# An expert tile built on chip from a stationary 0/1 matrix, with reordered broadcasts, norm stages and modulation loads

## The edit

1. The first slot tile: the 0/1 matrix is the stationary operand and the token rows stream through in halves of 512 columns; the rows are copied out by ScalarE and VectorE and turned by eight transposes. Before, each block of the token rows was stationary and the 0/1 matrix streamed, which gave the turned tile at once.
2. In the routing, the main slot and the 0/1 matrix come ahead of the overflow operations; the slot index for the scatters comes after both.
3. The broadcasts of the next layer's modulation rows run ahead of the overflow branch.
4. Modulation loads: a unit is now half the rows and all 1024 columns of a quantity (pieces of 4 KB, not 2 KB); a pair of units gives a pair of rows, over two banks; three bias buffers, not two.
5. In layer 0, the second pass's norm stages come one attention item later, and its squares two.

```diff
-        NORM_AT = [[(1, 0, 3), (4, 1, 0), (5, 1, 1), (7, 1, 2), (10, 1, 3)],
+        NORM_IN_AT = 4
+        NORM_AT = [[(1, 0, 3), (5, 1, 0), (6, 1, 1), (8, 1, 2), (11, 1, 3)],
...
-                    src = dram["ada_w"][l].rearrange("(p k) n -> p k n", k=KD)[:, :, col:col + 512]
+                    src = dram["ada_w"][l].rearrange("(p k) n -> p k n", k=KD)[:, 4 * half:4 * half + 4, col0:col0 + D]
                     b = ada_at(l, a, j)
-                    if b >= 2:
-                        sp.wait_ge(s_ada_rows, b - 1)
+                    if b >= 3:
+                        sp.wait_ge(s_ada_rows, b - 2)
...
-                for step in range(2):
+                ks = u % 2
+                if n - ks > 0:
+                    pe.wait_ge(s_ada_rows, n - ks)
+                for half in range(2):
                     for strip in range(4):
-                        k = 2 * strip + step
-                        last = T.matmul(ps[32 * strip:32 * strip + 32, 6 if a and u < 4 else n % 2, :], c_pad[:, k, :], w[:, k, :],
-                                        start=(step == 0), stop=(step == 1),
+                        last = T.matmul(ps[32 * strip:32 * strip + 32, (6 if a and u < 4 else 0) + half, :], c_pad[:, 4 * ks + strip, :],
+                                        w[:, strip, half * 512:(half + 1) * 512], start=(ks == 0), stop=(ks == 1),
...
                     for t in range(NQ[l]):
                         pe.wait_ge(s_one_hot, before(l, NQ) + t + 1)
-                        h = h2[:, t, :].rearrange("q (p k) -> q k p", k=KD)
-                        for k in range(KD):
-                            last = T.matmul(ps[:, 6 + k // 4, tok(k % 4)], h[:, k, :], one_hot[:, t, :],
-                                            start=(t == 0 and k % 4 == 0), stop=(t == NQ[l] - 1 and k % 4 == 3))
...
+                        for c in range(2):
+                            last = T.matmul(ps[:, 6 + c, :], one_hot[:, t, :], h2[:, t, c * 512:(c + 1) * 512],
+                                            start=(t == 0), stop=(t == NQ[l] - 1))
...
+                    pe.wait_ge(s_first_rows, 2 * (l + 1))
+                    h = first_rows.rearrange("q (p k) -> q k p", k=KD)
+                    for k in range(KD):
+                        last = T.transpose(ps[:, 6 + k // 4, tok(k % 4)], h[:, k, :], ident[:, :])
...
+                if l + 1 < DEPTH:
+                    for u in range(4):
+                        broadcast(l + 1, 0, u)
                 over = pe.value_load(flags[0:1, 4:5], min_val=0, max_val=1)
...
                 pe.wait_ge(s_over_sb, 5 * sum(OVER_BLOCKS[:l + 1]))
-                if l + 1 < DEPTH:
-                    for u in range(4):
-                        broadcast(l + 1, 0, u)
...
-            def rows(l, a, u):
+            def rows(l, a, second):
+                if second % 2 == 0:
+                    return
+                for u in (second - 1, second):
...
+                for t in range(n):
+                    V.scalar_tensor_tensor(out=one_hot[:, t, :], in0=slot_ids, scalar=near[:, n + t:n + t + 1],
+                                           in1=one_hot[:, t, :], op0=ALU.is_equal, op1=ALU.add).then_inc(s_one_hot, 1)
+
                 count = ps[:, 5, 96:96 + N_EXPERTS]
...
+                chain(V.tensor_tensor(own, masks_at, twice(over.rearrange("p t e -> p (t e)")), ALU.mult))
+                chain(V.tensor_reduce(far, own.rearrange("p j (t e) -> p (j t) e", t=n), AX_X, ALU.add))
+                chain(V.tensor_tensor(picked, near, far, ALU.add))
                 V.tensor_copy(slot_of[:, :, 0:n], picked.rearrange("p (j t) -> p j t", j=2)).then_inc(s_gates, 1)
```

More of the change, by code:

```diff
@@ L157, in build @@
         gates = sb("gates", [P, 2, NT])
-        ada_bias = sb("ada_bias", [P, 2, 512])
+        ada_bias = sb("ada_bias", [P, 3, 512])
         gate_rows = sb("gate_rows", [P, 2, 2, 512])
@@ L217, in build @@
         heT_buf = work1[:, 2 * D:2 * D + 512].rearrange("p (b n) -> p b n", b=2)
+        first_rows = work2[:, 0:D]
         h2T = work2[:, 0:2 * D].rearrange("p (b k n) -> p b k n", b=2, k=KD)
@@ L279, in build @@
         s_wslot = [sem(f"s_wslot{j}") for j in range(N_WSLOT)]
-        s_bias = [sem(f"s_bias{j}") for j in range(2)]
+        s_bias = [sem(f"s_bias{j}") for j in range(3)]
         s_normw = sem("s_normw")
@@ L365, in build @@
         s_one_hot = sem("s_one_hot")
+        s_first_ps = sem("s_first_ps")
+        s_first_rows = sem("s_first_rows")
         s_rank_ps = sem("s_rank_ps")
@@ L493, in load_unit @@
                     q, half = MOD_UNITS[j]
-                    col = (a * 3 + (1, 0, 2)[q]) * D + half * 512
-                    src = dram["ada_w"][l].rearrange("(p k) n -> p k n", k=KD)[:, :, col:col + 512]
+                    col0 = (a * 3 + (1, 0, 2)[q]) * D
+                    col = col0 + half * 512
+                    src = dram["ada_w"][l].rearrange("(p k) n -> p k n", k=KD)[:, 4 * half:4 * half + 4, col0:col0 + D]
                     b = ada_at(l, a, j)
-                    if b >= 2:
-                        sp.wait_ge(s_ada_rows, b - 1)
+                    if b >= 3:
+                        sp.wait_ge(s_ada_rows, b - 2)
                     elif b == 0:
                         sp.wait_ge(s_bias_zero, 1)
-                    sp.dma_start(ada_bias[0:2, b % 2, :],
-                                 dram["ada_b"][l:l + 1, col:col + 512].to_broadcast([2, 512])).then_inc(s_bias[b % 2], 16)
+                    sp.dma_start(ada_bias[0:2, b % 3, :],
+                                 dram["ada_b"][l:l + 1, col:col + 512].to_broadcast([2, 512])).then_inc(s_bias[b % 3], 16)
                 elif u[0] == "in":
@@ L507, in load_unit @@
                     src = dram["w_out"][l].rearrange("(k p) n -> p k n", p=P)[:, :, u[2] * 512:u[2] * 512 + 512]
-                sp.dma_start(unit_view(n), src).then_inc(s_wslot[slot], 16)
+                dst = wring[:, slot, :].rearrange("p (k n) -> p k n", k=4) if u[0] == "ada" else unit_view(n)
+                sp.dma_start(dst, src).then_inc(s_wslot[slot], 16)
             def load_norm_w(l, a):
@@ L684, in modulate @@
                 w_wait(pe, unit_at[("ada", l, a, u)])
[L685 to L689, removed]
-                for step in range(2):
+                w = wring[:, slot_at[unit_at[("ada", l, a, u)]][0], :].rearrange("p (k n) -> p k n", k=4)
+                ks = u % 2
+                if n - ks > 0:
+                    pe.wait_ge(s_ada_rows, n - ks)
+                for half in range(2):
                     for strip in range(4):
-                        k = 2 * strip + step
-                        last = T.matmul(ps[32 * strip:32 * strip + 32, 6 if a and u < 4 else n % 2, :], c_pad[:, k, :], w[:, k, :],
-                                        start=(step == 0), stop=(step == 1),
+                        last = T.matmul(ps[32 * strip:32 * strip + 32, (6 if a and u < 4 else 0) + half, :], c_pad[:, 4 * ks + strip, :],
+                                        w[:, strip, half * 512:(half + 1) * 512], start=(ks == 0), stop=(ks == 1),
                                         tile_position=(0, 32 * strip))
@@ L1057, in route @@
                 upto = chosen[:, N_EXPERTS * n:2 * N_EXPERTS * n]
-                T.matmul(ps[:, 5, 96:96 + N_EXPERTS], ones_mean[:, :], upto[:, tok16(n - 1)], start=True, stop=True).then_inc(s_count_ps, 1)
                 T.matmul(ps[:, 4, 64 + N_EXPERTS:64 + N_EXPERTS * n], ones_mean[:, :], upto[:, 0:N_EXPERTS * (n - 1)],
                          start=False, stop=True).then_inc(s_rank_ps, 1)
+                T.matmul(ps[:, 5, 96:96 + N_EXPERTS], ones_mean[:, :], upto[:, tok16(n - 1)], start=True, stop=True).then_inc(s_count_ps, 1)
             def experts(l):
@@ L1078, in first_tile @@
                         pe.wait_ge(s_one_hot, before(l, NQ) + t + 1)
-                        h = h2[:, t, :].rearrange("q (p k) -> q k p", k=KD)
-                        for k in range(KD):
-                            last = T.matmul(ps[:, 6 + k // 4, tok(k % 4)], h[:, k, :], one_hot[:, t, :],
-                                            start=(t == 0 and k % 4 == 0), stop=(t == NQ[l] - 1 and k % 4 == 3))
-                            if t == NQ[l] - 1 and k % 4 == 3:
-                                last.then_inc(s_turned_ps[0], 1)
+                        for c in range(2):
+                            last = T.matmul(ps[:, 6 + c, :], one_hot[:, t, :], h2[:, t, c * 512:(c + 1) * 512],
+                                            start=(t == 0), stop=(t == NQ[l] - 1))
+                            if t == NQ[l] - 1:
+                                last.then_inc(s_first_ps, 1)
+                    pe.wait_ge(s_first_rows, 2 * (l + 1))
+                    h = first_rows.rearrange("q (p k) -> q k p", k=KD)
+                    for k in range(KD):
+                        last = T.transpose(ps[:, 6 + k // 4, tok(k % 4)], h[:, k, :], ident[:, :])
+                        if k % 4 == 3:
```

(53 more changed lines are left out.)

## What the kernel has to compute

```python
for l in range(DEPTH):
    mod_l = silu_c @ ada_w[l] + ada_b[l]          # 6 x 1024 columns: shift, scale, gate, twice
    mod_c = silu_cc @ ada_w[l] + ada_b[l]
    h_l, h_c = modulate(rmsnorm(x, norm1_w[l]), sh1, sc1), ...
    o_c, o_l = mixing_sublayer(h_c, h_l, ...)
    x = x + g1 * o_l
    x = x + g2 * grouped_moe(modulate(rmsnorm(x, norm2_w[l]), sh2, sc2), ...)
    # the context stream likewise, in layer 0 only

def grouped_moe(h, ...):
    aff = sigmoid(t @ router_w)                   # choose the best group of 4 experts, then 2 in it
    for e in range(N_EXPERTS):
        he = silu(t @ w_gate[e]) * (t @ w_up[e])
        out = out + gates[:, e:e + 1] * (he @ w_down[e])
```

## Where the time went without the edit

| | before |
|---|---|
| median of three runs | 1113.15 us |
| the profiled execution, its span | 1109.58 us, 1107.8 us |
| TensorE matmuls busy | 949.3 us, 86% |
| VectorE, ScalarE, GpSimd busy | 33%, 20%, 10% |
| mean DMA rate | 221 GB/s |
| TensorE on the chain that ended last | 70% |

### Its profile

How to read it: one execution, slowest core, us unless ns; L and a number is a source line. 1 busy time by engine, 2 the same in 40 slices (tenths; PEclk the granted TensorE clock), 3 DMA queues, 4 the chain that set the end, 5 groups by cost and what they waited for, 6 DMA issues and landing times.

```text
span 1107.8 us, 10951 instructions
## 1 busy us (share of the span) xinstructions
PE 949.3 (86%) x4142; PEld 474.5 (43%) x4142; DVE 364.5 (33%) x756; ACT 220.4 (20%) x470; POOL 107.9 (10%) x196
## 2 busy tenths in 40 slices
PE   3899999877888997899998979999868886998883
PEld 0455555444343346533333326765533454333221
DVE  1510178246652225121111127019245233111012
ACT  0210112335431012001111113132443121010011
POOL 1100000104310002100000021010004002000001
PEclk9899999878999996999999989999868988999997
DMA  8922579100572539578999672327008648689983
GB/s 313 381 78 76 186 286 406 46 1 1 198 278 95 186 135 398 211 244 308 358 360 412 230 284 77 129 66 264 14 0 297 254 173 321 228 305 356 417 348 133
DMA packets 84418, 245.16 MB, mean 221 GB/s; under 512 B 6736, under 2 KB 17616, under 8 KB 80000
## 3 DMA queue, kind: packets, MB, share of 16 engines
q1 hardware_dynamic: 72688, 203.21, 49.7%
q0 software_dynamic: 7776, 28.32, 6.8%
q10 hardware_dynamic: 3888, 12.72, 2.9%
HBM read 212.25 MB, written 31.98 MB: 220 GB/s over the span
## 4 chain that ended last, share of the span: by engine, by line
PE 70%; DVE 9%; DMA 8%; issue 5%; ACT 3%; SPq 2%; POOL 1%; PEldq 0%; DVEq 0%; ACTq 0%; POOLq 0%; PEld 0%
PE ps L753 16%; PE ps L1119 14%; PE ps L1167 7%; DMA wring<-in_ada_w 5%; PE ps L1031 5%; PE ps L733 4%; PE ps L705 3%; PE ps L693 3%; PE ps L1081 2%; PE ps L1095 2%; SPq L523 2%; DMA tail_buf<-in_moe_w_down 2%; PE ps L832 1%; PE ps L1275 1%; PE ps L968 1%
## 5 line engine op out<-in xcount | busy, mean ns | idle before, releaser
L753 PE MATMUL ps<-wring,hT_buf 128*128 128x384 f32 (+3 forms) x576 | 176.0, 465 | 0.0
L1119 PE MATMUL ps<-wring,hT_buf 128*64 128x512 f32 x352 | 160.9, 619 | 4.8 <-DMA mla_buf<-in_moe_w_up 4.3
L753 PEld LDWEIGHTS ps<-wring,hT_buf 128*128 128x128 f32 x576 | 107.0, 191 | 67.5 <-issue 5.9
L1119 PE MATMUL ps<-dec_buf,hT_buf 128*64 128x512 f32 x192 | 91.7, 624 | 6.0 <-DVE hT_buf L2109 2.6
L1119 PE MATMUL ps<-mla_buf,hT_buf 128*64 128x512 f32 x176 | 82.8, 610 | 0.4 <-issue 0.4
L2109 DVE COPY hT_buf<-ps 128x512 f32<-128x512 f32 x48 | 33.2, 691 | 139.2 <-PE ps L1095 118.1
L693 PE MATMUL ps<-wring,c_pad 128*32 128x512 f32 x384 | 50.7, 652 | 23.0 <-DMA wring<-in_ada_w 22.9
L1119 PEld LDWEIGHTS ps<-wring,hT_buf 128*64 128x64 f32 x352 | 44.3, 141 | 46.5 <-issue 43.9
L1832 DVE SCALAR_TENSOR_TENSOR work<-work,conv_vec 128x512 f32<-128x512 f32 (+1 forms) x120 | 63.8, 610 | 0.0
L1031 PE MATMUL ps<-wring,hT_buf 128*128 128x512 f32 x144 | 63.8, 592 | 0.0
L1167 PE MATMUL ps<-wring,work 128*64 128x512 f32 x184 | 49.2, 609 | 0.8 <-DVEq L2150 0.8
(11 more groups left out here) (242 smaller groups left out, 1204.8 us busy)
## 6 DMA issues: line engine op xcount, KB each, us to landing
wring<-in_ada_w SPq DMA_DIRECT2D x24, 2048.0 KB, 8.7
wring<-in_moe_w_down SPq DMA_DIRECT2D x15, 1024.0 KB, 13.9
tokens<-slots POOLq DMA_DIRECT2D x30, 512.0 KB, 6.7
wring<-in_moe_w_gate SPq DMA_DIRECT2D x28, 512.0 KB, 8.4
wring<-in_moe_w_up SPq DMA_DIRECT2D x28, 512.0 KB, 9.2
tail_buf<-in_moe_w_down SPq DMA_DIRECT2D x14, 1024.0 KB, 14.7
wring<-in_w_in SPq DMA_DIRECT2D x8, 1536.0 KB, 12.0
slots<-work ACTq DMA_DIRECT2D x24, 512.0 KB, 6.7
```

The source lines that it names most:

```text
L753: last = T.matmul(ps[:, 4 + j % 2, cols], hT[:, k, tok(t)], w[:, k, cols], start=(k == 0), stop=(k == KD - 1))
L1119: last = T.matmul(ps[half, i % 2, :].rearrange("p (u n) -> p u n", u=2), slot_hT[:, v, kk, half], gu_of(l, pair, e)[:, :, kk, :], start=(k ...
```

## Timing with the edit

The kernel now needs 0.57% less time.

The changed kernel took 1106.23 us (median of 20 runs, 1099.67 to 1112.66) against 1113.28 us of the kernel before in the same comparison (20 runs, 1106.93 to 1121.46): about 6 to 7 us less, a ratio of 0.9943 with a 95% interval of 0.9925 to 0.9961 (4 to 8 us). The profiled execution took 1105.45 us, its span is 1103.7 us, and its mean granted clock is 0.929 (0.930 before), so the mean clock doesn't explain the difference.

A forecast was written before the change was run, and what follows sets the result against it. TensorE is busy for 86% of the span, so gains must come from stretches where it waits. Terms of 1 + 1 + 2 + 2.5 + 2, near 9 us off 1113, gave 1104 us, range 1093 to 1112.

The forecast's parts named there:

- First slot tile: Experts' first tile: 6 us of earlier work mostly becomes waiting for the second tile; 1 us gained in layer one, nothing in two.
- Broadcasts ahead of the overflow branch: End of layer one's experts: broadcasts moved ahead fill no part of the branch, which still follows them; about 1 us gained.
- Modulation loads at the start: TensorE's 22.9 us of modulation waits: third bias buffer starts the third load at once, fourth still waits; 2 us gained.
- Larger pieces and the output projection's serial loads: Loads in larger pieces and the out-projection's serial loads: 2.5 us gained.
- Norm stages: Norm stages moved by one attention item: 2 us gained, partly given back in front of the modulation at item 14.
- The strongest way to the other side: Whole kernel: later slot index and trailing broadcasts paid in full, nothing gained, 1119 us; slower given 0.05.
- later slot index: Routing: slot index comes behind the 0/1 matrix and three small operations, 2.7 us later, 1.5 in layer two.
- trailing broadcasts: Modulation loads: two broadcasts now trail the fourth load, which waits for a pair of rows; a possible cost of 1.5 us.

## Review

### Why the prediction was nearly right in the time and wrong in its steps

The forecast was 1104 us, as near 9 us saved (its five terms add up to 8.5); 1106.23 us were measured, 6 to 7 us less than before. That the sum came out near is luck, since two errors of its steps stand against each other: parts of the change gained more than forecast, and a loss that no step named took all of the surplus and 2 to 3 us more.

**The main cause of the measured outcome.** The change saves about 13.5 us in the stretches it touches, and the experts, whose code it doesn't touch, give 6.3 us of it back, because TensorE waits for its own instructions behind taken branches. In the profile these are four waits for "issue" in front of the experts' transposes, 12.9 us together (2.7 to 4.0 each), where the kernel before has 3.6 us. With each goes one fetch of 16 KB of instructions, of about 1 us. They stand exactly at the four expert groups in which TensorE jumps over the long body of a branch. The change shortens TensorE's program by 80 instructions ahead of layer 0's branches and by 111 ahead of layer 1's, which moves them against the blocks of 256 instructions in which code is fetched. With 111 empty instructions put back at the start of the changed kernel the waits fell to 3.4 us and the time to 1098.37 us, a ratio of 0.987 (0.9822 to 0.9919), which is disjoint from the changed kernel's 0.9943 (0.9925 to 0.9961). With 145 empty instructions put into the kernel before, which has none of the change, it became slower, 1.0071 (1.0041 to 1.01), with 12.9 us of such waits. In layer 1 the waits go with the place in all profiles. In the kernel before and in the four runs with 111 or 112 empty instructions, whose branches stand at the old place or one instruction ahead of it, only the second of the three jumps waits, 2.6 to 3.1 us. In the changed kernel and in the kernel before with 145 empty instructions, which stand within one instruction of each other, all three wait, 2.5 to 4.5 us. With the first tile put back, one instruction behind the old place, the second and the third do. In layer 0 it isn't the place alone: with the tile put back its jump stands where the kernel before has it, and waits 2.48 us in place of 0.50. So the change is worth 1.3% where the jumps cost what they did before, and 0.6% where the code fell by chance.

The Trainium skill, "Runtime: NRT & Kernel Launch", section "Instruction fetch mechanics", says that an engine's code is refilled in blocks of 16 KiB, that fetching ahead goes strictly in order, and that "A taken branch whose target isn't in the current 2-page window forces a DMA fetch of the target page before execution can continue". The traces agree on the blocks and on the branch: the 45 fetches are of 16 KB, and one of them goes with each wait of 2.5 to 4.5 us at a taken branch. In what order code is fetched ahead no run here shows.

That the branch to the short body costs anything in the experts was not in the forecast at all, though the kernel before already showed one such wait of 3.06 us. This is the step that is missing from it.

**First slot tile: forecast 1 us in layer 0 and nothing in layer 1; found 2.4 to 3.4 and 0.8 to 1.9.** With the tile put back as before in the changed kernel, last logits to second tile took 35.5 and 26.0 us, as against 32.1 to 33.1 and 24.1 to 24.8 in five runs with it. The mechanism was right: the second tile now waits 2.96 us in layer 0 for its loads from HBM, and the slot index came 2.6 us later relative to the logits (2.7 forecast). Wrong were two prices. The loads were issued 4.36 us behind the last scatter, where the forecast had taken 6.18 from layer 1 of the kernel before, so the later index didn't delay them (452.22 us, 453.01 before). And the loads themselves were taken too long. The forecast took 7.4 us from their issue to the transposes as their landing time. In the kernel before TensorE was busy with the first tile's up projection until then, so it was the engine that was late. In the changed kernel the transposes ran 3.9 us after the issue (452.22 to 456.15), and that includes the wait for the data. An interval between an issue and its first use is a bound for the landing, not its size, as long as the user has no wait at the load.

**Broadcasts ahead of the overflow branch: forecast 1 us, found about 1.4.** From the experts' end to the combine's end it took 30.7 us with them put back behind the branch and 31.1 and 29.5 in the kernel before without and with empty instructions, against 28.0 to 29.9 in five runs with them ahead; the groups overlap. The combine's first matmul came 7.5 us sooner in the changed kernel (649.86 for 657.34), but of this 2.9 us had been gained earlier, and in the combine some was given back to other waits.

**Modulation loads at the start: forecast 2 us, found 0.2 to 0.7.** Layer 0's first transposes moved from 39.06 to 38.83 us, and to 38.36 with the tile put back. TensorE's total wait for these loads fell from 22.9 to 22.1 us only: a third bias buffer lets a load begin sooner, but the first wait, the longest, went from 11.0 to 10.5 us.

**Larger pieces and the output projection's serial loads: forecast 2.5 us, found about 1.** Packets fell from 84,418 to 72,130, but the median landing of a 2 MB load hardly moved: 8.7 us in three runs with the old pieces, 8.3 to 8.9 in five with the new ones. From layer 0's output projection to its last logits it took 90.2 us with the old loads, and 89.1 in the mean of the five runs with the new ones.

**Norm stages: forecast 2 us, partly given back; found none in layer 0 and 0.4 to 4.6 in layer 1.** In layer 0's attention the changed kernel led the kernel before by 0.4 us at its start, by 4.8 at item 6 and by 0.3 from item 12 on: the return was foreseen, but it was complete, and it came ahead of item 14. In layer 1, which was not considered, attention took 51.3 to 54.9 us in five runs with the later squares (mean 53.0) and 55.3 to 55.9 in three without them; with this part put back it took 55.3. With the squares one item later, ScalarE stands 1.64 us at them, where it stood 3.05 us with the next exponential behind them.

**The strongest way to the other side** was 1119 us, with later slot index and trailing broadcasts paid in full. It didn't come: the slot index was late as forecast, and the tile's gain was larger.

**What stays open.** In the profiled pair the changed kernel takes 2.1 us longer from layer 0's combine to layer 1's attention; with the code moved it is 0.1 us, and nothing was tried to explain it. In a wait of 2.7 to 4.0 us the fetch itself fills 1 us; what fills the rest the records don't show. What sets the moment at which a fetch begins isn't shown either, and it is what parts the two cases of layer 0's jump at one place (2.3 us before TensorE ran out of work in the kernel before, 0.3 us with the tile put back). That a jump waits when it lands beyond the block that follows the current one, or within a few instructions of a block's end, is argued from the count and doesn't cover that jump; a position without any such wait was not tried. The tile's worth in the total, at equal place of the code, was not measured, since the run with the old tile had 9.3 us of these waits.

### What to carry to other kernels

When an edit changes the number of an engine's instructions ahead of a taken branch, look at that engine's "issue" waits behind the branch in both traces before believing the difference: here they made 0.6% out of 1.3%, and 0.7% slower out of no change at all. A control costs little: the same kernel with empty instructions put where the engine waits anyway, once in the changed kernel and once in the one before. And a transfer's landing time is read only where its user stands waiting for it; elsewhere the interval belongs to the user.

### What the runs showed of the hardware that was not expected

- A taken branch over some 400 instructions of TensorE cost either 0 to 0.8 us or 2.5 to 4.5 us. In layer 1 one instruction of difference in length was enough to change sides (a wait of 3.90 us behind the last jump, which the kernel before doesn't have); in layer 0 one jump changed sides at the same place (2.48 for 0.50 us).
- In every one of these waits, in all eight profiles, TensorE's next matmul began 2.3 to 3.0 us after the fetch began, though the fetch itself took about 1 us. In layer 0 the wait was what TensorE's work did not cover of 2.8 us: 2.5 to 2.8 us where the fetch began at most 0.3 us before TensorE ran out of work, 0.50 and 0.79 us where it began 2.3 and 2.0 us before, and nothing where it began 2.8 to 3.4 us before.
- The 45 fetches of 16 KB are the same number in the kernel before, in the changed one and in the four with 111 or 112 empty instructions (44 with the old tile, 46 with 145 empty instructions). Apart from the waits at taken branches, no "issue" wait behind the first matmul is longer than 1.72 us in any of these profiles.
- 145 empty instructions before the first matmul put layer 0's first transposes 3.7 us later with the old modulation loads; 111 or 112 with the new loads left them at 38.5 to 40.1 us (38.83 without).
- A load of 2 MB in pieces of 4 KB landed in 8.3 to 8.9 us (medians of 24 loads in five runs), in pieces of 2 KB in 8.7 us (three runs).
